# First row gathers of a mixture-of-experts stage moved ahead of the expert ranking, with the next round's beside the closing units

### What is the reference?

```python
def moe_ffn(h, router_w, router_b, w_gate, w_up, w_down):
    t = h.reshape(-1, shp[-1])
    aff = jax.nn.sigmoid((t @ router_w).astype(jnp.float32))
    sel = (aff + router_b).reshape(-1, N_GROUPS, EXPERTS_PER_GROUP)
    best = jnp.argmax(jnp.sum(lax.top_k(sel, TOP_K)[0], axis=-1), axis=-1)
    ...
    _, idx = lax.top_k(sel, TOP_K)
    w = jnp.take_along_axis(aff, idx, axis=-1)
    w = w / jnp.sum(w, axis=-1, keepdims=True)
    gates = jnp.sum(jax.nn.one_hot(idx, N_EXPERTS) * w[..., None], axis=1)
    for e in range(N_EXPERTS):
        he = jax.nn.silu(t @ w_gate[e]) * (t @ w_up[e])
        out = out + gates[:, e:e + 1] * (he @ w_down[e])

# per layer:  h_lat = h_lat + g_f * moe_ffn(f_l, ...)
```

### What was edited?

The head of the first round (slot lists 0 and 1, their sums over partitions and their two gathers) moves from inside the round to ahead of the ranking of the experts; GpSimd and TensorE do it before they load the number of rounds. Within a round, the last two units do the same for a possible next round, from token places already reduced by what this round took; the reduction moves up there from the round's end. As the gather buffer is then in use to the end, the rows that come back take other buffers. In layer 1 all results of experts are scaled by the gate row as they leave PSUM, the gathered rows are added to the tokens in two steps each instead of ScalarE's scaling and three steps, and the order of these steps among the last results changes.

```diff
-        back = [gathered[0], diag[:, 1, :], Yb[:, 0, :], XT[:, 0, :, :].rearrange("p k c -> p (k c)")]
-
-        back_joined = [gathered[0], h[:, 0, :], diag[:, 1, :], h[:, 1, :]]
+        back = [XT[:, 1, :, :].rearrange("p k c -> p (k c)"), diag[:, 1, :], Yb[:, 0, :], XT[:, 0, :, :].rearrange("p k c -> p (k c)")]
+
+        back_joined = [back[3], h[:, 0, :], diag[:, 1, :], h[:, 1, :]]
...
+            return Round(first + n_round, upto_now(lambda p: len(p.units())), upto_now(lambda p: len(p.units())) + 2 * l,
+                         upto_now(lambda p: len(p.units()) // 2 * 16) + 16 * l,
...
-                    sp.wait_ge(S(f"gathered{c}"), first * (len(PLANS[0].units()) // 2 * 16) + 16)
+                    sp.wait_ge(S(f"gathered{c}"), first * (len(PLANS[0].units()) // 2 * 16) + 16 * (l + 1))
...
-                    pe.wait_ge(S("onehot_dve"), r.units + (u + 1))
-                    if u > 0:
-                        pe.wait_ge(S("who_dve"), r.units + u)
+                    pe.wait_ge(S("onehot_dve"), r.heads + (u + 1))
+                    if u > 0 or l > 0:
+                        pe.wait_ge(S("who_dve"), r.heads + u)
...
+                for u in range(2):
+                    who(round_of(l, rounds_run[-1], 0), u)
+                first, R = load_rounds(pe, l)
+                rounds_run.append(R)
                 with pe.Fori(0, R) as n_round:
                     r = round_of(l, first, n_round)
                     pe.wait_ge(S("round_dve"), r.all + (l + 1))
-                    who(r, 0)
-                    who(r, 1)
                     turn_x(r, 0)
...
-                        if plan.opens(q) and u + 2 < len(units):
+                        if plan.opens(q):
+                            if plan.joined and u + 1 == len(units):
+                                pe.wait_ge(S("slots_act"), n_round + 1)
                             who(r, u + 2)
...
-                    for i in range(T):
+                    for i in range(0 if plan.joined else T):
                         t = t0 + i
                         act.wait_ge(S(f"back{2 * i % 4}"), backs(l, 2 * i, first, n_round))
-                        from_ = back_joined[2 * i] if plan.joined else back[2 * i % 4]
-                        A(from_ if plan.joined else tokA[:, t, :], from_, ACT.Identity, scale=gate2[:, 1, t:t + 1]).then_inc(S("half_act"), 1)
+                        A(tokA[:, t, :], back[2 * i % 4], ACT.Identity, scale=gate2[:, 1, t:t + 1]).then_inc(S("half_act"), 1)
...
+            def slots_of(l, r, u):
+
+                T, t0 = len(tiles(l)), tiles(l)[0]
+                plan = PLANS[l]
+                units = plan.units()
+                if u >= 2 or l > 0:
+                    dve.wait_ge(S("who_pe"), r.heads + (u - 1))
+                if u >= 1 or l > 0:
+                    dve.wait_ge(S("onehot_dve"), r.heads + u)
+                qs = units[u % len(units)]
+                v = plan.ranks[qs[0]]
+                n, each = len(qs), P // len(qs)
+                src = placeR if 2 <= u < len(units) else place
+                hot = onehot[:, 0:T, :]
+                V.tensor_tensor(hot.rearrange("p t (a s) -> p t a s", a=n),
+                                const[:, C_IOTA:C_IOTA + each].unsqueeze(1).unsqueeze(1).to_broadcast([P, T, n, each]),
+                                src[:, t0:NT, v:v + n].unsqueeze(3).to_broadcast([P, T, n, each]), ALU.is_equal
+                                ).then_inc(S("hot_steps"), 1)
+                dve.wait_ge(S("hot_steps"), 2 * r.heads + (2 * u + 1))
+                V.tensor_tensor(hot, hot, spread(const[:, C_TOK:C_TOK + T], P), ALU.mult
+                                ).then_inc(S("hot_steps"), 1)
+                dve.wait_ge(S("hot_steps"), 2 * r.heads + (2 * u + 2))
+                V.tensor_reduce(owner[:, u % 2, :], hot.rearrange("p t s -> p s t"), AX.X, ALU.add
+                                ).then_inc(S("onehot_dve"), 1)
+
+            def who(l, r, u):
+
+                dve.wait_ge(S("who_pe"), r.heads + (u + 1))
+                if u >= 2:
+                    dve.wait_ge(S(f"gathered{u % 2}"), r.gathers + (u // 2) * 16)
+                V.tensor_scalar(slot_i[:, u % 2:u % 2 + 1], ps[:, 7, 0:1], NO_TOKEN, None, ALU.add).then_inc(S("who_dve"), 1)
...
+                link(V.tensor_scalar(pl, heads(ps[:, 3, 0:NE * T], T), 4096.0, None, ALU.add))
+                link(V.tensor_tensor(pl[:, 1:T, :], pl[:, 1:T, :], sums[:, 0:T - 1, :], ALU.add))
+                link(V.tensor_tensor(pl, pl, ch, ALU.mult))
+                link(V.tensor_scalar(pl, pl, -4096.0, None, ALU.add))
+                r = round_of(l, rounds_run[-1], 0)
+                slots_of(l, r, 0)
                 link(V.scalar_tensor_tensor(key[:, 2:NE], count[:, 2:NE], float(NE), iota[:, 2:NE], ALU.mult, ALU.subtract))
                 link(V.tensor_tensor(perm[:, :, :], repeat(key, NE), spread(key, NE), ALU.is_gt))
+                who(l, r, 0)
+                slots_of(l, r, 1)
                 link(V.tensor_reduce(rank, perm[:, :, :], AX.X, ALU.add))
                 link(V.tensor_scalar(baseE, rank, float(plan.big), None, ALU.is_lt))
                 link(V.scalar_tensor_tensor(capE, rank, float(plan.wide), baseE, ALU.is_lt, ALU.add))
                 link(V.tensor_scalar(capE, capE, 32.0, float(SMALL_CAP), ALU.mult, ALU.add))
+                who(l, r, 1)
...
-                link(V.tensor_scalar(pl, heads(ps[:, 3, 0:NE * T], T), 4096.0, None, ALU.add))
-                link(V.tensor_tensor(pl[:, 1:T, :], pl[:, 1:T, :], sums[:, 0:T - 1, :], ALU.add))
-                link(V.tensor_tensor(pl, pl, ch, ALU.mult))
-                link(V.tensor_scalar(pl, pl, -4096.0, None, ALU.add))
...
-                    if q in plan.joined:
+                    if plan.joined:
+                        bank = 4 if q == NE - 1 else 3
                         for half in range(2):
                             s = slice(64 * half, 64 * half + 64)
-                            o = V.tensor_tensor(Yb[s, q % 2, 0:512], ps[s, 3 + q % 2, :], grow[s, 1, 512 * half:512 * half + 512], ALU.mult)
+                            o = V.tensor_tensor(Yb[s, q % 2, 0:512], ps[s, bank, :], grow[s, 1, 512 * half:512 * half + 512], ALU.mult)
+                        for g in range(4 if plan.middle(q) else 0):
+                            s = slice(32 * g, 32 * g + 32)
+                            o = V.tensor_tensor(Yb[s, q % 2, 512:768], ps[s, 4, 0:256], grow[s, 1, 256 * g:256 * g + 256], ALU.mult)
                         o.then_inc(S("y_dve"), 1)
...
                 def add_gathered(i):
 
                     t, q = t0 + i, 2 * i + 1
-                    sum_ = back_joined[2 * i]
-                    dve.wait_ge(S(f"back{q % 4}"), backs(l, q, first, n_round))
-                    dve.wait_ge(S("half_act"), ended(l, first, n_round, i + 1))
-                    V.scalar_tensor_tensor(sum_, back_joined[q], gate2[:, 0, t:t + 1], sum_, ALU.mult, ALU.add
-                                           ).then_inc(S("both_dve"), 1)
-                    dve.wait_ge(S("both_dve"), ended(l, first, n_round, i + 1))
-                    V.tensor_tensor(sum_, sum_, grow[:, t // 2, :], ALU.mult).then_inc(S("gated_dve"), 1)
-                    dve.wait_ge(S("gated_dve"), first * NT + n_round * 2 * T + (2 * i + 1))
-                    V.tensor_tensor(h[:, t, :], h[:, t, :], sum_, ALU.add).then_inc(S("gated_dve"), 1)
+                    for n in range(2):
+                        if n == 1:
+                            dve.wait_ge(S("both_dve"), ended(l, first, n_round, i + 1))
+                        dve.wait_ge(S(f"back{(q - 1 + n) % 4}"), backs(l, q - 1 + n, first, n_round))
+                        V.scalar_tensor_tensor(h[:, t, :], back_joined[q - 1 + n], gate2[:, 1 - n, t:t + 1], h[:, t, :], ALU.mult, ALU.add
+                                               ).then_inc(S(("both_dve", "gated_dve")[n]), 1)
...
-                    for u in range(2):
-                        slots_of(r, u)
-                        who(r, u)
                     rows_of_round(r)
                     for q in range(NE):
                         u = plan.unit_of(q)
-                        if plan.opens(q) and u + 2 < len(units):
-                            slots_of(r, u + 2)
+                        if plan.opens(q) and u + 2 == len(units):
+                            pl = place[:, t0:NT, :]
+                            V.tensor_tensor(pl, pl, repeat(capE, T), ALU.subtract).then_inc(S("row_steps"), 1)
+                            dve.wait_ge(S("row_steps"), r.all * 23 + (n_round * 4 + 27 if plan.joined else 23))
+                        if plan.opens(q):
+                            slots_of(l, r, u + 2)
                         product(r, q)
-                        if plan.opens(q) and u + 2 < len(units):
-                            who(r, u + 2)
-                        if plan.joined and q == NE - 1:
-                            add_gathered(0)
+                        if plan.opens(q):
```

(52 more changed lines are left out.)

### What does the profiler show before the change?

The page is one execution under the profiler, slowest core; times in us unless marked ns, Lnnn a source line. Parts: engine busy times, 40 slices in busy tenths (PEclk is TensorE's granted clock), DMA queues, the critical chain, the costliest instruction groups (busy, mean ns, idle before and its releaser), DMA issues.

```text
span 1315.9 us, 17739 instructions
## 1 busy us (share of the span) xinstructions
PE 1161.7 (88%) x7360; PEld 653.9 (50%) x7360; DVE 403.9 (31%) x759; ACT 219.7 (17%) x417; POOL 136.1 (10%) x118
## 2 busy tenths in 40 slices
PE   4899998999999389999999189998999579999875
PEld 1444444767644245654564055554865355645442
DVE  0131123794322741212111423034832531111004
ACT  2120221112220411110010222131121210111101
POOL 0002011550000010000000200211400010000001
PEclk9799999989999779999999689999999879999998
DMA  9222114652370478999997541137517469999995
GB/s 380 108 109 78 65 64 172 245 191 80 134 299 9 184 281 339 399 425 422 427 424 268 165 169 64 64 128 261 218 65 320 160 268 374 411 426 426 428 427 216
DMA packets 34481, 318.87 MB, mean 242 GB/s; under 512 B 6497, under 2 KB 7649, under 8 KB 16737
## 3 DMA queue, kind: packets, MB, share of 16 engines
q1 hardware_dynamic: 22432, 292.03, 55.3%
q10 hardware_dynamic: 7072, 13.11, 2.8%
q0 software_dynamic: 4896, 12.59, 2.7%
HBM read 308.79 MB, written 14.16 MB: 245 GB/s over the span
## 4 chain that ended last, share of the span: by engine, by line
PE 77%; DMA 11%; DVE 7%; ACT 2%; issue 2%; SPq 0%; POOL 0%; DVEq 0%; ACTq 0%; POOLq 0%
PE ps L843 14%; PE ps L1185 12%; PE ps L1087 6%; PE ps L830 6%; PE ps L1217 6%; PE ps L1188 4%; DMA ring<-in_w_mod 3%; DMA arena<-in_w_down 3%; PE ps L776 3%; PE ps L1191 2%; PE ps L1000 2%; DMA arena<-in_w_gate 2%; PE ps L1226 2%; PE ps L1162 2%; PE ps L1016 2%
## 5 line engine op out<-in xcount | busy, mean ns | idle before, releaser
L843 PE MATMUL ps<-ring,featT 128*128 128x512 f32 (+1 forms) x480 | 186.9, 550 | 0.0
L843 PEld LDWEIGHTS ps<-ring,featT 128*128 128x128 f32 x480 | 90.7, 190 | 92.3 <-issue 89.9
L1185 PE MATMUL ps<-arena 128*64 128x256 f32 x896 | 104.5, 387 | 5.9 <-ACT arena L1512 2.4
L2055 DVE TENSOR_TENSOR arena<-arena,ps 128x256 f32<-128x256 f32 (+2 forms) x32 | 15.6, 488 | 254.5 <-PE ps L1185 132.1
L1185 PEld LDWEIGHTS ps<-arena 128*64 128x64 f32 x896 | 64.7, 139 | 43.4 <-issue 15.8
L830 PE MATMUL ps<-featT,ring 128*128 128x512 f32 (+1 forms) x192 | 82.5, 588 | 2.3 <-ACT featT L1337 2.3
L1087 PE MATMUL ps<-ring,featT 128*128 128x512 f32 x192 | 82.7, 592 | 0.0
L2069 DVE COPY arena<-ps 128x512 f32<-128x512 f32 (+2 forms) x30 | 25.0, 834 | 142.2 <-PE ps L1217 65.5
L2314 POOL DMA_INDIRECT arena<-ffn_rows,slot_i x22 | 24.1, 1094 | 412.0 <-DVE slot_i L2047 412.0
L1519 ACT ACTIVATE arena<-ps 128x256 f32<-128x256 f32 (+2 forms) x32 | 14.0, 437 | 308.6 <-PE ps L1185 144.4
L1188 PE MATMUL ps<-arena 128*128 128x512 f32 x128 | 59.5, 622 | 2.3 <-ACT arena L1512 2.3
(11 more groups left out here) (314 smaller groups left out, 1611.2 us busy)
## 6 DMA issues: line engine op xcount, KB each, us to landing
ring<-in_w_mod SPq DMA_DIRECT2D x21, 2048.0 KB, 8.2
arena<-in_w_up SPq DMA_DIRECT2D x20, 2048.0 KB, 16.7
arena<-in_w_gate SPq DMA_DIRECT2D x16, 2048.0 KB, 16.8
ring<-in_w_down SPq DMA_DIRECT2D x12, 2048.0 KB, 13.3
arena<-in_w_down SPq DMA_DIRECT2D x12, 2048.0 KB, 17.7
ring<-in_w_in SPq DMA_DIRECT2D x10, 2048.0 KB, 7.9
ring<-in_w_gate SPq DMA_DIRECT2D x8, 2048.0 KB, 18.9
ring<-in_w_out SPq DMA_DIRECT2D x4, 2048.0 KB, 8.3
```

The costliest lines, as they stand in the source:

```text
L843: o = mm(bank[:, lo:hi], featT[:, k, P * i:P * i + P], W[:, k, lo:hi], start=k == 0, stop=k == KD - 1)
L1185: o = mm(ps[64 * half:64 * half + 64, m, 0:256], X_[:, k, at:at + SMALL_CAP], W[:, k, 256 * half:256 * half + 256], start=k == 0, stop=k = ...
```

### How long did it take before?

| what | value |
|---|---|
| time, median of 3 (us) | 1318.07 (1317.95 to 1320.23) |
| the profiled execution: time, span (us) | 1317.74, 1315.9 |
| TensorE busy | 1161.7 us, 88% |
| VectorE busy | 403.9 us, 31% |
| ScalarE busy | 219.7 us, 17% |
| GpSimd busy | 136.1 us, 10% |
| granted TensorE clock, mean | 0.947 |
| HBM read | 308.79 MB, 245 GB/s over the span |
| chain that ended last, by engine | PE 77%, DMA 11%, DVE 7%, ACT 2% |

### What was predicted before the run?

Layer 0's experts were taken as bound by TensorE, layer 1's by a weight stream, both starting from the first turned rows. Heads -3.2 and -3.2 and tail -6.5, about -13 us, gave 1305 us, range 1301 to 1311.

### Did it help?

Change in run time: -0.86%.

| kernel | median (us) | ratio to before, 95% interval |
|---|---|---|
| before, in the same job | 1319.15 (1317.95 to 1321.6, 4 runs) | 1 |
| the change | 1307.00 (1305.67 to 1308.72, 4 runs) | 0.9914 [0.9888, 0.9941] |
| the change, timed again in a later job | 1308.97 (1303.29 to 1309.93, 6 runs) | 0.9928 [0.9906, 0.9951] |

The change is faster, by 12.2 us in its own job and by 9.1 us in the later one (before had 1318.06 us there). Three medians of this document count one execution in a slower state (before in the later job, the change with the tail put back, the change with the gathers held back), and without it they are 1317.45, 1312.40 and 1315.53 us, which makes the later gain 8.5 us and moves no other reading. The profiled execution took 1305.67 us with a span of 1303.8 us, at a mean granted clock of 0.953.

The account below looks back on a forecast made before the run.

Parts of the forecast that it names:

- Heads: Start of each layer's expert round: lists and gathers ahead of the ranking save 3.5 us in layer 0, 3.2 in layer 1.
- the landing behind the last slot write: Head of each layer: the wait for gathered rows after the last slot write disappears, 2.4 us and 2.1 us.
- VectorE's two waits for TensorE: Head of each layer: twice 0.68 us of waiting disappears under ranking steps.
- Both heads reach the end: Expert stages of both layers: nothing starts before the first gathered rows are turned; 3.2 us counted off the total for each.
- Tail: Layer 1 after the last down-projection: new order and two-step gathered sums end the last addition near 1306.3, 6.5 us sooner.
- the second join: Layer 1's tail, adding the last expert's result: takes 3.8 us after the first ends near 1301.3, then a 1.2 us addition.
- The delay of the row gathers: Layer 1's tail: the doubled scaling of result 13 delays the row gathers by 0.7 us, absorbed by the new order.
- The price of the closing lists: Closing units: two added list matmuls cost some 0.3 us in layer 0; in layer 1 they hide under the weight stream.
- The feared way: Closing units: added lists and gathers hold TensorE for one 4.6 us landing each, four times, giving 1323 us; slower 0.03.

### Why was the prediction right in sum, and wrong in three steps?

The main cause of the measured 12.2 us is twofold. The first rows of each layer's experts land while VectorE still ranks the experts: from the copy of the token sums to the first turned rows (the head of a layer) it took 12.90 and 10.84 us, before 17.22 and 14.10, so 4.3 and 3.3 us. And the closing work of layer 1 behind the last down-projection (the tail) took 7.5 us, before 14.5. With only the gathers held back to the round's opening the kernel took 1316.16 us, with only the tail put back 1312.91 us, against 1307.00 with the change and 1319.15 before.

- **Heads: the mechanism was right, one size too small.** The prediction took the landing behind the last slot write and VectorE's two waits for TensorE as what disappears, 3.5 and 3.2 us. Layer 0 measured 4.3: the opening also came closer to the end of the ranking than before (the pause ahead of it was 0.98 us and became 0.40), which gave 0.6 of the missing 0.8 us and which the sum had not allowed for. Layer 1 measured 3.26, in part by luck: of the two waits 0.21 us stayed (0.27 in layer 0), and a shorter pause ahead of the opening (1.00 us instead of 1.34) made up for it.
- **Both heads reach the end.** The prediction had each layer's experts start from the first turned rows, so that the whole stage moves with them. From there to the last down-projection's end layer 0 took 266.0 us before and 266.5 with the change, layer 1 237.6 and 238.0. In layer 1 the weight stream started 2.55 us earlier in relation to the first turn (3.46 us behind it before, 0.91 after), and the stage is not shorter for it.
- **Tail: close in size, wrong in its last steps.** The prediction had 6.5 us from scaling the last-but-one expert's result ahead of the gathered sums, and from sums of two steps instead of three and a scaling. It measured 7.0. With only the old order of those steps the tail was 3.0 us longer by the traces, so order and shorter sums have about half each. But the prediction let the second join end the tail, at the 3.8 us that it had before, with one addition of 1.2 us behind it. That join took 1.99 us, behind 0.71 us of idle time instead of 2.38 and at a granted clock of 1.00 instead of 0.50. What ended last was VectorE: behind the scaling of the last result it had the second gathered sum (2.6 us) and both additions (2.35 us), a path that the prediction did not count. From that scaling to the end the prediction has 5.8 us and the trace 5.0; that the sum came so close is luck.
- **The delay of the row gathers was not absorbed.** The prediction had the doubled scaling of the last stored result (1.39 us instead of 0.69) hidden by the new order. But VectorE works without a pause from the landing of the second row, 1292.87, to the last addition's end, 1300.59, so what delays the rows delays the end. The row gathers started 4.63 us ahead of the last down-projection before and 3.19 with the change. They started 3.45 us ahead with the old tail put back, which leaves in the lists and gathers for a round that never comes (the closing lists), and 3.90 with those left out (at the second timing), which leaves the scaling in. So the scaling has 0.3 to 0.7 us of the delay and the lists 0.7 to 1.2. The tail's 7.0 us are what was left after it.
- **The price of the closing lists was the step that failed by most.** The prediction priced the lists and gathers for a round that never comes at 0.3 us. With them left out the kernel took 1303.96 us, and at a second timing 1302.58 us beside 1308.97 with them, so by the medians they cost 3 to 6 us. The feared way (TensorE waiting for a landing, four times) did not happen. What the traces show at both timings is 1.7 us: 0.6 us of list matmuls in layer 0, and 1.1 us in the tail, as the last store in front of the row gathers took 10.8 to 11.2 us to land instead of 9.8 to 10.1, beside 576 packets that carry nothing. The rest is open. Layer 0's last down-projection took 5.35 us instead of 3.65 in four of five traces with the lists, at a granted clock of 0.68, and in none of three without; but the idle time ahead, 2.13 us, was the same at either clock, and no run shows that the lists bring it about.
- **The sum held because the misses offset each other.** Heads and tail gave 14.6 us where 13.2 were expected, and the closing lists took back more than the 0.3 us expected; between two executions the untouched parts of the kernel differ by as much. So that the median of 1307.00 lies 2 us from the forecast of 1305 is in part luck.

### What carries over to other kernels?

What a stage's start waits for can be issued as soon as its own inputs are known, even if that delays the decision that opens the stage, as long as it lands before the opening. The Trainium skill (DMA: Bandwidth & Descriptors, Rules for kernel authors) has the rule to issue a DMA early and to wait on its semaphore late; the heads agree, 4.3 and 3.3 us shorter. Put results that feed the last matmuls ahead of sums that only the last addition needs, and price those matmuls by the clock that they will have once the idle time in front of them is gone. Work for a case that doesn't come up is not free just because it hides under a busy engine: count its packets, and time the kernel without it, as the medians without it were 3.0 and 6.4 us lower here.

### What did the runs show of the hardware?

- A gather whose indices all lie out of bounds moved no bytes and still ran as DMA work: the four of them added 576 packets to the gathers' queue, 144 each on average, at an unchanged 12.59 MB. The last three gathers of layer 1, two of them such ones, took 10.3 to 10.9 us (median of the three) from issue to landing in the weight stream.
- TensorE's granted clock is not the same from one execution to the next at the same place: the last down-projection of layer 0, always behind 2.13 us of idle time, ran at 1.00 or at 0.68, 3.65 or 5.35 us. The first unit of layer 0, the same work in every trace, took from 18.4 to 20.0 us, its first matmuls at 0.50. The Trainium skill (TensorE: Matmul & The Clock Gate, Part 1: The HAM clock gate) says that the number of matmuls at the low clock varies from run to run; the traces agree.
